# Casting the merge weights once, from DRAM to DRAM, ahead of their use

### What does this kernel compute?

```python
mod = silu(c) @ w_ada + b_ada
shift, scale, gate = split(mod, 3)
h = rmsnorm(x, g_norm) * (1 + scale) + shift
sc_b, sc_c, sc_v, sc_g, rg_v, rg_g, m_a, m_b = split(h @ w_in)     # 1024 -> 8704 columns
y_a = (sc_b * causal_conv3(sc_c * sc_v) * silu(sc_g)) @ sc_w_out
v = causal_conv4(rg_v)
r, i = sigmoid(blockdiag(v, w_a) + b_a), sigmoid(blockdiag(v, w_x) + b_x)
a = exp(-8 * r * softplus(-lam))
y_b = (scan(h = a*h + sqrt(1 - a*a) * i * v) * silu(rg_g)) @ rg_w_out
merged = sigmoid(m_a + b) * y_a + sigmoid(m_b + b) * y_b
x = rmsnorm(x + gate * (merged @ w_out), g_final)
```

### Which lines change?

The casts into the ring are kept only for the conditioning pieces and for `A` and `R` of tile 0. All eight `M` pieces, and the three `A` pieces that had their second cast at tile 2, are cast once by DMAs that GpSimd issues and that go from the f32 weights in DRAM to the bf16 scratch in DRAM; they pass no SBUF slot and wait for none. Every use of `M`, from tile 0 on, loads bf16. Two halves of `w_out` (`wout`) are cast in the same sequence. The sequence's times on the plan's clock are 140 us for the first and 7 us from one to the next, and from 290 us, 14 us apart, for the three `A` pieces. The plan lets a copy of such a piece begin no sooner than 14 us after its cast. Six of the plan's lags for other engines' operations are altered, too.

```diff
 def from_f32(key):
-    if key[0] in ("ada", "gt") or key[1] == 0:
-        return True
-    return (key[0] == "M" and key[1] == 1) or (key[0] == "A" and key[1] == 2 and key[2] in LATE_A)
+    return key[0] in ("ada", "gt") or (key[0] in "AR" and key[1] == 0)
 
 
 def to_scratch(key):
-    if key[0] in ("ada", "gt") or not from_f32(key):
-        return False
-    if key[0] == "M":
-        return key[1] == 1
-    return key[0] == "R" or key[1] == (2 if key[2] in LATE_A else 0)
+    return key[0] in "AR" and from_f32(key) and not (key[0] == "A" and key[2] in LATE_A)
+
+
+AHEAD = [("M", 0), ("M", 1), ("M", 2), ("M", 3), ("wout", 0), ("M", 4), ("M", 5), ("wout", 1), ("M", 6), ("M", 7)] + [("A", j) for j in LATE_A]
+AHEAD_FROM, AHEAD_STEP, AHEAD_LATE = 140.0, 7.0, 290.0
+
+
+def ahead_at(n):
+    return AHEAD_FROM + AHEAD_STEP * n if AHEAD[n][0] != "A" else AHEAD_LATE + 2 * AHEAD_STEP * (n - 10)
+
+
+AHEAD_AT = {key: ahead_at(n) for n, key in enumerate(AHEAD)}
...
-LAG = dict(cA=0.1, uA=2.4, pmul=0.4, u1=3.4, u0=0.6, tg=1.8, gm=2.2, pa=3.15, rb=0.1, vi=1.1, sg=0.1, vb=6.0, c2=2.0,
-           c1=0.8, c0=0.95, sgm=2.6, cmb=6.7, tr=0.95, ti=0.7, ea=0.1, e2=0.8, rt=1.0, tim=1.8, tail=6.0, tail_step=4.0,
-           ga=0.1, ya=0.1, og=0.1, oadd=2.1, osq=3.3, ost=3.85, opow=4.9, osc=5.5, st=2.35, pow=3.8, xn=4.7)
+LAG = dict(cA=0.1, uA=2.4, pmul=0.4, u1=3.4, u0=0.6, tg=1.8, gm=2.2, pa=3.15, rb=0.1, vi=1.25, sg=0.1, vb=6.0, c2=2.0,
+           c1=0.8, c0=0.95, sgm=3.1, cmb=6.7, tr=0.8, ti=0.7, ea=0.1, e2=0.8, rt=1.0, tim=1.8, tail=6.0, tail_step=4.0,
+           ga=1.0, ya=0.1, og=0.1, oadd=0.1, osq=3.3, ost=3.85, opow=4.9, osc=5.5, st=2.35, pow=3.8, xn=4.2)
...
                 if from_f32(key):
                     cast_t = max(cast_t, at + 1.5) + 7.0
                     land = cast_t + 1.5
-                    if key in (("R", 0, 1), ("M", 0, 4), ("M", 0, 6)):
-                        cast_t += 7.0
-                        land += 7.0
+                    if key == ("R", 0, 1):
+                        cast_t += 6.0
+                        land += 6.0
                 else:
-                    copy_t = max(copy_t, at + 0.5) + 3.4
+                    copy_t = max(copy_t, at + 0.5, AHEAD_AT.get((key[0], key[2]), 0.0) + 14.0) + 3.4
                     land = copy_t + 1.5
...
+        if engine == "pool":
+            for key, t in AHEAD_AT.items():
+                put(t, "ahead", *key)
...
-                if key in (("M", 0, 4), ("M", 0, 6)):
-                    hf = key[2] // 2 - 2
-                    na = 4096 // RUN
-                    e.wait_ge(made["xn1"], 2 * hf + 2)
-                    e.dma_start(out=wout[:].rearrange("p k n -> p (k n)").rearrange("p (a n) -> p a n", n=RUN)[:, hf * na:hf * na + na, :],
-                                in_=wout_d[:, hf * na:hf * na + na, 0:RUN]).then_inc(wout_in, 16)
                 if key[0] in ("ada", "gt"):
                     src = wada_d[key[1] + (4 if key[0] == "gt" else 0)][:, :, 0:RUN]
-                elif key[0] == "M":
-                    src = wm_d[key[2]][:, :, 0:MROW]
                 else:
                     src = wall_d[piece_id(key)][:, :, 0:RUN]
-                nco = MCOLS if key[0] == "M" else 4096
-                e.dma_start(out=slots[slot][:, 0:nco].rearrange("p (a n) -> p a n", a=4096 // RUN), in_=src).then_inc(ring_cast[slot], 16)
+                e.dma_start(out=slots[slot][:, 0:4096].rearrange("p (a n) -> p a n", a=4096 // RUN), in_=src).then_inc(ring_cast[slot], 16)
+            elif op == "ahead":
+                name, j = args
+                na = 4096 // RUN
+                if name == "wout":
+                    e.wait_ge(made["xn1"], 2 * j + 2)
+                    e.dma_start(out=wout[:].rearrange("p k n -> p (k n)").rearrange("p (a n) -> p a n", n=RUN)[:, j * na:j * na + na, :],
+                                in_=wout_d[:, j * na:j * na + na, 0:RUN]).then_inc(wout_in, 16)
+                    continue
+                p = piece_id((name, 0, j))
+                src = wm_d[j][:, :, 0:MROW] if name == "M" else wall_d[p][:, :, 0:RUN]
+                nco = MCOLS if name == "M" else 4096
+                e.dma_start(out=wsc_d[p][:, 0:nco].rearrange("p (a n) -> p a n", a=na), in_=src).then_inc(saved[p], 16)
```

### What does the profiler show before the change?

The page is one execution under the profiler, slowest core; times in us unless marked ns, Lnnn a source line. Parts: engine busy times, 40 slices in busy tenths (PEclk is TensorE's granted clock), DMA queues, the critical chain, the costliest instruction groups (busy, mean ns, idle before and its releaser), DMA issues.

```text
span 1477.2 us, 23806 instructions; the slowest of 8 cores (1458.8 to 1477.2 us)
## 1 busy us (share of the span) xinstructions
PE 1399.9 (95%) x6624; PEld 636.9 (43%) x6624; DVE 1012.7 (69%) x1535; ACT 872.8 (59%) x1313; POOL 266.0 (18%) x552
## 2 busy tenths in 40 slices
PE   0899999789999999999999999999999999999996
PEld 0444444334444444444444444444444444444442
DVE  3367886768686676788577875877667875777514
ACT  3337887665686347874488446874488645873211
POOL 2111012321222011220111101220012211220013
PEclk9899999999999999999999999999999999999998
DMA  9999677798999963467444854358433774435511
GB/s 203 190 182 207 170 160 144 125 231 227 248 192 235 300 222 124 146 168 262 158 137 147 238 194 143 127 166 263 176 125 139 210 250 148 142 122 188 194 61 71
DMA packets 64720, 263.50 MB, mean 178 GB/s; under 512 B 21712, under 2 KB 21840, under 8 KB 45264
## 3 DMA queue, kind: packets, MB, share of 16 engines
q1 hardware_dynamic: 52608, 215.59, 43.9%
q0 software_dynamic: 11408, 44.30, 19.6%
q10 hardware_dynamic: 576, 2.10, 0.5%
HBM read 262.76 MB, written 39.32 MB: 204 GB/s over the span
## 4 chain that ended last, share of the span: by engine, by line
PE 84%; DMA 8%; issue 2%; DVE 2%; ACT 1%; POOL 1%; DVEq 0%; POOLq 0%; ACTq 0%; SPq 0%
PE bank L674 57%; PE bank L782 9%; PE bank L774 7%; PE bank L818 6%; DMA ring_s<-wada 5%; PE bank L760 2%; PE bank L752 2%; DMA ring_s<-wm 1%; DMA ring_s<-wsc 1%; DMA xb_s<-x 1%; PE bank L808 0%; DVE vbuf_s L1096 0%; PE bank L793 0%; PE bank L728 0%; PE pst L711 0%
## 5 line engine op out<-in xcount | busy, mean ns | idle before, releaser
L674 PE MATMUL bank<-hT_s,ring_s 128*128 128x512 bf16 x4096 | 904.5, 380 | 10.4 <-DMA ring_s<-wm 8.6
L674 PEld LDWEIGHTS bank<-hT_s,ring_s 128*128 128x128 bf16 x4096 | 400.3, 98 | 495.8 <-issue 17.0
L1096 DVE SCALAR_TENSOR_TENSOR vbuf_s<-rbuf_s,cst_s,vbuf_s 128x512 f32<-128x512 f32 x240 | 179.9, 750 | 114.5 <-ACT vbuf_s L906 80.2
L782 PE MATMUL bank<-prg_s,ring_s 128*128 128x512 bf16 x640 | 148.6, 379 | 1.3 <-DVE prg_s L1149 1.3
L1314 POOL TENSOR_TENSOR merged_s<-ubuf_s,gbuf_s 128x512 bf16<-128x512 f32 x64 | 88.7, 1386 | 192.0 <-DVE gbuf_s L1160 191.9
L818 PE MATMUL bank<-wout_s,merged_s 128*128 128x512 bf16 x484 | 109.4, 379 | 3.1 <-DVE gbuf_s L1071 2.2
L774 PE MATMUL bank<-pa_s,ring_s 128*128 128x512 bf16 x448 | 105.8, 379 | 0.0
L864 ACT ACTIVATE pbuf_s<-bank 128x512 f32<-128x512 f32 x64 | 38.2, 596 | 114.5 <-PE bank L674 109.1
L1136 DVE TENSOR_TENSOR_SCAN trb_s<-ab_s,hst_s,tib_s 128x512 f32<-128x512 f32 x80 | 102.5, 1282 | 4.8 <-DVE hst_s L1130 0.2
L875 ACT ACTIVATE ubuf_s<-pbuf_s,prm_s 128x512 f32<-128x512 f32 x64 | 51.8, 809 | 83.0 <-DVE pbuf_s L1052 83.0
L782 PEld LDWEIGHTS bank<-prg_s,ring_s 128*128 128x128 bf16 x640 | 62.6, 98 | 77.0 <-issue 1.7
(11 more groups left out here) (138 smaller groups left out, 1758.6 us busy)
## 6 DMA issues: line engine op xcount, KB each, us to landing
ring_s<-wsc SPq DMA_DIRECT2D x82, 1024.0 KB, 6.4
ring_s<-wsc SPq DMA_DIRECT2D x48, 1088.0 KB, 6.0
xb_s<-x SPq DMA_DIRECT2D x59, 512.0 KB, 5.2
ring_s<-wm POOLq DMA_DIRECT2D x16, 1088.0 KB, 14.9
out<-vbuf_s SPq DMA_DIRECT2D x28, 512.0 KB, 4.1
ring_s<-wall POOLq DMA_DIRECT2D x11, 1024.0 KB, 42.9
wsc<-ring_s SPq DMA_DIRECT2D x9, 1024.0 KB, 11.5
wsc<-ring_s SPq DMA_DIRECT2D x8, 1088.0 KB, 9.6
```

The source lines that it names most:

```text
L674: ins = e.matmul(bk(key)[:, :], lhsT=w[:, o:o + 128], rhs=hT[i % 2][:, kc, :], start=(kc == 0), stop=(kc == 7))
L782: ins = e.matmul(bk(key)[:, :], lhsT=w[:, o:o + 128], rhs=prg[:, i % 2, kc, :], start=(kc == 0), stop=(kc == NRC - 1))
L1096: e.scalar_tensor_tensor(out=vbuf[:, n % 4, :], in0=rbuf[n % 2][:, t:t + TT], scalar=cst[:, C_RGW + 4 * j + t:C_RGW + 4 * j + t + 1], in1= ...
```

### How long did it take before?

| what | value |
|---|---|
| time, median of 3 runs (lowest to highest) | 1599.66 us (1475.31 to 1704.09) |
| the profiled execution: time | 1479.23 us |
| the profiled execution: span of the slowest core | 1477.2 us |
| spans of the eight cores | 1458.8 to 1477.2 us |
| TensorE busy with matmuls | 1399.9 us (95%) |
| VectorE, ScalarE, GpSimd busy | 1012.7, 872.8, 266.0 us |
| TensorE busy in 0 to 50 us | 12.24 us |
| TensorE busy in 250 to 300 us, granted clock | 42.40 us, 0.93 |
| TensorE busy in 600 to 800 us, granted clock | 200.00 us, 1.00 |
| busy share of the DMA engines, 100 to 150, 150 to 200, 200 to 250 us | 1.01, 0.61, 0.80 |
| the same, 300 to 350, 450 to 500, 600 to 800 us | 0.92, 1.00, 0.53 |
| read from DRAM, written to it, over the span | 262.76 MB, 39.32 MB |

### What happened to the run time?

Slower: a run takes 2.7% more time than it did.

The changed kernel is slower. Its time is 1518.14 us against 1478.74 us in the same set of runs; the ratio is 1.0274, with a 95% interval of 1.0245 to 1.0302.

A forecast was written before the change was run, and what follows sets the result against it. TensorE sets the pace in the first two merge passes, sometimes dry awaiting casts. Gain 8.6 + 2.0 + about half of 3.8, some 12 us, less 2 us; from 1479.23 profiled and 1475.31 fastest timed: 1466 us, range 1450 to 1482.

The forecast's parts named there:

- Eight casts in place of sixteen: Merge weights: sixteen casts into ring slots and eight stores go; eight casts from DRAM to DRAM come, freed from slot waits.
- 6.0 us to land: Ring slots: a slot then waits for a bf16 copy, 6.0 us to land in place of 14.9 us.
- 2 us for fuller queues: Between 150 and 210 us: copies find the queues fuller, so 2 us are taken off the gain.
- The expected gain of 12 us: Tile 0 and tile 1 stretch: 8.6 + 2.0 and about half of 3.8 us gained, some 12 us.
- The waits for merge casts and the gate piece: On the path: 8.6 us of waits for merge casts, 3.8 us for the gate piece behind them on the same queue.
- The three conv casts: Three late conv casts with their stores go; three from DRAM to DRAM come, without a slot wait; no size given.
- The strongest way to the other side: Ten casts 7 us apart take 14.9 us each; the last one's copy blocks SyncE and x loads; waits 15 us longer, 1490 us.
- The lags: Shifted lags of the other engines: priced at nothing.

### Why was the prediction wrong?

**The main cause.** From 140 to 330 us the DMA engines have little time to spare, and the change adds DMA work to exactly that stretch, while what it saves lies later. The packets that started there took 191 us of sixteen engines after against 155 us before, in a stretch of 190 us. With the copies of tile 0's merge pieces cut from 4352 to 256 columns, and nothing else changed, the ratio to before falls from 1.0274 to 1.0159, and the DMA time to 171 us. A second cause of the same kind lies later, at 350 to 385 us, where the new conv casts run beside loads of x: with the three conv pieces cast at tile 2 as before, the ratio falls to 1.0172. These two account for 1.1% and 1.0% of a loss of 2.7%.

**"Eight casts in place of sixteen": true over the span, wrong in the stretch.** The prediction counted transfers of the whole kernel and priced their end by the waits of tile 0. But of the sixteen casts, eight lay in tile 1's merge, and so did the eight stores. There the kernel before kept TensorE busy without a gap, so dropping them saved nothing:

```profile
350.00:400.00 50.00, 50.00 (x245) 23.19 (x244) 34.48 (x52) 32.62 (x51) 9.63 (x19) 1.00 0.91 238
400.00:450.00 50.00, 50.00 (x234) 22.62 (x232) 37.75 (x54) 38.71 (x60) 14.15 (x23) 1.00 0.95 199
```

(These are the stretch, its length and TensorE's busy time; the last three columns are the granted clock, the DMA share and GB/s.) In tile 0 eight casts stayed eight casts, and eight copies came on top: 1024 packets at about 500 ns over 16 engines, 32 us of DMA time.

**A copy "6.0 us to land", and 2 us for fuller queues: the terms that were mis-sized.** The prediction let a ring slot wait 6.0 us for a bf16 copy in place of 14.9 us for a cast. The 6.0 us were the median of the whole span, most of it steady state with a DMA share near 0.53. Between 170 and 300 us, where the first copies run, they took 14.6 to 48.2 us, and TensorE waited 33.1 us for loads from the scratch. The 2 us set aside for fuller queues stand against 28 us that were lost between the 840th and the 1000th matmul (200 and 236 us in the kernel before). The largest wait, 11.39 us, was for a recurrence piece of tile 1 that the change leaves alone; it took 48.2 us to land, and 11.2 us before. The Trainium skill, DMA: Bandwidth & Descriptors, section Issuing engines are not separate DMA queues, says that DMAs started by ScalarE, SyncE or GpSimd all run on the same 16 DMA engines and interleave. This case's traces agree: the x loads of SyncE's queue landed after 26.8 us beside two casts of GpSimd's queue and after 7.7 us without them.

**The expected gain of 12 us was there, in part.** The waits for merge casts and the gate piece are gone, and between the 1000th and the 1400th matmul (236 and 336 us before) the changed kernel makes up 7 us. Just before, it had lost four times as much.

**The three conv casts were not priced at all.** The prediction named them among what is removed and what is put in, and gave their new place no price. In their new place they run beside the x loads of the first output projection. VectorE, waiting in order for x, kept banks full, and TensorE stood 12.8 us. With these casts back in tile 2 this wait is gone, and with it the 14 us that the change loses between the 1400th and the 1500th matmul.

**The strongest way to the other side named the right place and the wrong size.** It had casts of 14.9 us each, the last landing near 290 us, and its copy holding up SyncE, 1490 us in all. The casts took 74.3 us to land (median), and SyncE did wait for them:

```profile
SPq L1388 <- DMA wsc<-wm: 28.3, 4, 13.4
```

That row is of SyncE's waits after, 140 to 350 us (total, times, longest). But the order alone isn't the cause. With the copies thinned these waits were 6.2 us, and some 18 us were still lost by the 1000th matmul. The kernel before, with only its merge stores moved from tile 1 to tile 0, has no chain from cast to copy, and it is 1.0% slower all the same; it has a wait of its own, though, 7.5 us of GpSimd for a store, so it doesn't tell traffic from waiting.

**Spacing the casts wider didn't help.** With the conv pieces as before and the casts 13 us apart in place of 7 us, the ratio is 1.0187 against 1.0172. That doesn't clear the early start: the first cast was sent at 154.70 us in this run, where the kernel before sent its first merge cast at 189.40 us.

**The lags were priced at nothing and cost little:** with the old ones the ratio is 1.0259 in place of 1.0274, and the intervals overlap.

**What stays open.** With thin copies, the conv pieces as before and wider spacing, the kernel is still 0.8% slower than before. Two readings are left. A cast that writes to DRAM took longer than one into a slot: its packets took 553 ns in that run, those of the kernel before 439 ns. Over 2048 packets and 16 engines that is about 15 us of DMA time, which fits the 13 us that the stretch still has over before. The other reading is that casts which no longer wait for a slot run beside a load that is needed sooner. In that run TensorE waited 12.4 us for one recurrence piece of tile 1, whose load, issued at 211.77 us, took 37.3 us; from 211 to 250 us GpSimd's casts took 69.8% of the engines. The kernel before issued that load at 211.24 us and had it after 11.2 us; its next merge cast waited for a slot until 224.17 us, and from 211 to 223 us the casts' share was 0.4%. No run changed only the casts' target or only their start, so how the 0.8% divide between these two and the lags wasn't settled.

### What carries over to other kernels?

Before a transfer is moved or split in two, sum the DMA time of the stretch in which it will run, not that of the span: bytes saved later, where TensorE is never short of work, don't pay for bytes added where the DMA engines are near full. Read a transfer's landing time from that stretch, too, because the median of the span describes the steady state. And ask what else lands there: the loads that paid most here, a recurrence piece and the x tiles, weren't part of the change.

### What did the runs show that was not expected?

In these runs a cast from DRAM to DRAM cost more DMA time than the same cast into SBUF. Packets of 4352 bytes (mean of eight cores, 140 to 400 us) took 439 ns before and 441 ns with the stores moved to tile 0, both into a slot, against 548 to 565 ns in the six kernels that cast into the scratch. Fuller engines alone don't explain it: in the run with thin copies, conv pieces as before and casts 13 us apart, the packets of 4096 bytes of the casts into SBUF took 424 ns, against 416 ns in the kernel before.

TensorE pays for some waits twice. This is the kernel after, busy time by stretch around the 11.39 us wait (columns as above):

```profile
249.00:262.00 13.00, 1.60 (x7) 0.52 (x6) 2.20 (x5) 2.60 (x4) 1.40 (x2) 0.76 1.01 192
262.00:266.00 4.00, 4.00 (x11) 1.44 (x10) 0.00 (x0) 0.57 (x2) 0.00 (x0) 0.51 0.99 190
...
271.00:275.00 4.00, 4.00 (x20) 1.78 (x19) 2.76 (x4) 2.68 (x5) 0.19 (x1) 1.00 0.97 202
```

TensorE worked 1.60 of 13.00 us, and when its load had come the granted clock stood at the lower level (0.51, so 1.2 GHz in place of 2.4): the 16 matmuls from 261.65 us took 5.69 us, those from 270.70 us, at 1.00, took 3.61 us.
